# A chunked RWKV-7 recurrence: 64-row building products in one go, level masks applied at the accumulator, chunk loop written out

### Which function is being tuned?

```python
def step(S, inp):
    r_t, k_t, v_t, d_t, kk_t, a_t = inp
    sk = jnp.einsum('bhij,bhj->bhi', S, kk_t)
    S = (S * d_t[:, :, None, :] - sk[..., :, None] * (kk_t * a_t)[:, :, None, :]
         + v_t[..., :, None] * k_t[:, :, None, :])
    return S, jnp.einsum('bhij,bhj->bhi', S, r_t)

S0 = jnp.zeros((B, H, N, N), jnp.float32)
_, out = lax.scan(step, S0, seq)
```

### Which lines change?

The block-diagonal copies of beta and kappa become one tile `BK`, in which each half of 64 partitions holds both side by side, and `AR` holds alpha and rho side by side. `within` multiplies them with contractions over 64 rows, one half to bank 0 and one to bank 1, in place of ab, ak and rm. The masks that pick what is wanted are applied on 64-row parts as VectorE takes the results out. N is no longer masked per level: the whole N is multiplied with X, and the level's mask, transposed once at the start, is applied when VectorE takes the product out to `Pm`. ScalarE now does the copy of Y and builds `BK` and `AR`. BK is transposed once in place of two tiles. The transposes and w are put between the two products of the levels 1 to 3. The next chunk's `within` stands behind each u of this chunk, its `begin` and `masks` on VectorE ahead of and between this chunk's `carry`. `RM` has two buffers, and `U` and `Wm` have their own. All chunk loops are written out. In the diff, lines taken out of the engines' programs are left away; they are in the function above.

```diff
...
@@ -431,26 +431,28 @@
...
-    names = ["bdA", "bdB", "bdK", "bdV", "N", "AK", "RM", "btok", "ktok", "vtok", "X", "Y", "Pm", "ST"]
-    B = [{n: take() for n in names + [f"lev{i + 1}" for i in range(LEVELS)]} for g in range(NG)]
-    for s in B:
-        s["Wm"], s["U"] = s["Pm"], s["X"]
+    names = ["bdA", "BK", "AR", "bdV", "N", "AK", "RM0", "RM1", "btok", "ktok", "vtok", "X", "U", "Y", "Pm", "Wm", "ST"]
+    B = [{n: take() for n in names} for g in range(NG)]
+    turned_masks = [take(), take()]
     bk = [[k.bank[4 * g + i][:, :].rearrange("p (q c) -> p q c", q=GRP) for i in range(4)] for g in range(NG)]
     ident = k.c("ident")
     over = lambda m: m.rearrange("p (q c) -> p q c", q=1).to_broadcast([P, GRP, m.shape[1]])
-    strict = over(k.c("strict"))
+    strict = k.c("strict")
+    part = [slice(64 * e, 64 * e + 64) for e in range(2)]
+    half = lambda x, e, f: x[part[e], :, part[f]]
+    low = lambda m, e, f: m[part[e], part[f]].rearrange("p (q c) -> p q c", q=1).to_broadcast([64, GRP, CH])
     levm = k.c("lev").rearrange("p (l c) -> p l c", l=6)
-    lev = [over(levm[:, l, :]) for l in range(6)]
-    incl = k.c("incl").rearrange("p (q c) -> p q c", q=1).to_broadcast([P, 2 * GRP, CH])
+    lev0 = over(levm[:, 0, :])
+    levT = [over(turned_masks[l // 4][:, l % 4, :]) for l in range(LEVELS)]
     idn = over(ident)
     both = (0, 1)
+    C = range(NCH)
+    at = lambda c, g: 2 * c + g + 1
+    per = lambda n, c, g: n * at(c, g)
+    lat = lambda c, l, g, n=LEVELS: 2 * n * c + 2 * l + g + 1
+    mix = lambda s, c: s[f"RM{c % 2}"].rearrange("p q c -> p (q c)").rearrange("p (i q c) -> p i q c", i=2, c=CH)
 
     with nc.Block() as block:
...
         @block.tensor
         def _(pe):
             def four(bank, lhs, rhs, sem, width=P, add=None):
@@ -467,212 +469,275 @@
                     last = pe.transpose(bank[:, q, :], src[:, q, :], ident)
                 last.then_inc(sem, 1)
 
-            with pe.Fori(0, NCH) as c:
+            def within(c, g):
+                s = B[g]
+                pe.wait_ge(S["built_key"], per(6, c, g))
+                if c:
+                    pe.wait_ge(S["w_sb"], at(c - 1, g))
+                    pe.wait_ge(S["y_end"], at(c - 1, g))
+                else:
+                    pe.wait_ge(S["mask_copied"], 2)
+                for q in range(GRP):
+                    for e in both:
+                        last = pe.matmul(bk[g][e][:, q, :], s["BK"][part[e], q, :], s["AR"][part[e], q, :],
+                                         start=True, stop=True)
+                        if q == GRP - 1:
+                            last.then_inc(S[f"st{e}"], 1)
+
+            for l in range(LEVELS):
+                last = pe.transpose(bk[0][l // 4][:, l % 4, :], levm[:, l + 1, :], ident)
+            last.then_inc(S["masks"], 1)
+            for g in both:
+                within(0, g)
+            for c in C:
                 for g in both:
...
+                    pe.wait_ge(S["y1"], at(c, g))
+                    if c:
+                        pe.wait_ge(S["out"], at(c - 1, g))
+                    turn(bk[g][2], B[g]["Y"], S["ty"])
                 for l in range(LEVELS):
                     for g in both:
                         s = B[g]
...
                         if l == 0:
...
+                            pe.wait_ge(S["x1"], at(c, g))
+                            if c:
+                                pe.wait_ge(S["sum"], at(c - 1, g))
                         else:
...
+                            pe.wait_ge(S["x"], lat(c, l - 1, g, LEVELS - 1))
+                        four(bk[g][3], lambda q: s["N"][:, q, :], lambda q: s["X"][:, q, :], S["p"])
                         if l > 0:
...
+                            if l == 1:
+                                pe.wait_ge(S["kmask"], per(2, c, g))
+                                pe.wait_ge(S["rmask"], per(4, c, g))
+                            turn(bk[g][1], s["X"], S["yt"])
                     for g in both:
                         s = B[g]
...
+                        if l == 1:
+                            turn(bk[g][0], s["BK"], S["ts"])
+                        if l == 2:
+                            pe.wait_ge(S["btok"], per(2, c, g))
+                            pe.wait_ge(S["ktok"], per(2, c, g))
+                            pe.wait_ge(S["built_v"], per(2, c, g))
+                            turn(bk[g][0], s["bdV"], S["tv"])
+                        if l == 3:
+                            pe.wait_ge(S["vtok"], at(c, g))
+                            pe.wait_ge(S["built_bd"], per(2, c, g))
+                            if c:
+                                pe.wait_ge(S["state"], at(c - 1, g))
+                            four(bk[g][0], lambda q: s["bdA"][:, q, :], lambda q: s["ST"][:, q, :], S["w"],
+                                 add=[(lambda q: s["AK"][:, q, :], lambda q: s["vtok"][:, q, :])])
+                    for g in both:
+                        s = B[g]
+                        pe.wait_ge(S["p_sb"], lat(c, l, g))
+                        if l > 0:
+                            pe.wait_ge(S["y_sb"], lat(c, l - 1, g, LEVELS - 1))
                         if l < LEVELS - 1:
...
+                            four(bk[g][2], lambda q: s["Y"][:, q, :], lambda q: s["Pm"][:, q, :], S["xp"])
                         else:
                             four(bk[g][1], lambda q: s["Pm"][:, q, :], lambda q: s["Y"][:, q, :], S["py"])
                 for g in both:
...
+                    s = B[g]
+                    pe.wait_ge(S["w_sb"], at(c, g))
+                    pe.wait_ge(S["y_end"], at(c, g))
+                    four(bk[g][3], lambda q: s["Y"][:, q, :], lambda q: s["Wm"][:, q, :], S["u"])
+                    if c + 1 < NCH:
+                        within(c + 1, g)
                 for g in both:
...
+                    s = B[g]
+                    rc = lambda q, g=g: rho[:, GRP * g + q, c * CH:(c + 1) * CH]
+                    rmv = mix(s, c)
+                    ob = k.bank[4 * g + 2][:, 0:GRP * CH].rearrange("p (q c) -> p q c", c=CH)
+                    pe.wait_ge(S["u_sb"], at(c, g))
+                    four(bk[g][3], lambda q: s["btok"][:, q, :], lambda q: s["U"][:, q, :], S["ds"],
+                         add=[(lambda q: s["ktok"][:, q, :], lambda q: s["vtok"][:, q, :])])
                     four(ob, lambda q: s["ST"][:, q, :], rc, S["o"], width=CH,
...
+                         add=[(lambda q: s["U"][:, q, :], lambda q: rmv[:, 0, q, :]),
+                              (lambda q: s["vtok"][:, q, :], lambda q: rmv[:, 1, q, :])])
 
         @block.vector
         def _(dve):
+            def build(c, g):
+                if c:
+                    dve.wait_ge(S["w"], at(c - 1, g))
+                for e in both:
+                    dve.tensor_copy(half(B[g]["bdA"], e, e), alp[part[e], GRP * g:GRP * g + GRP, c * CH:(c + 1) * CH]
+                                    ).then_inc(S["built_bd"], 1)
+
+            def begin(c, g):
+                s = B[g]
+                if c:
+                    dve.wait_ge(S["py"], at(c - 1, g))
+                for e in both:
+                    dve.wait_ge(S[f"st{e}"], at(c, g))
+                    dve.tensor_tensor(half(s["N"], e, e), half(bk[g][e], e, 0), low(strict, e, e),
+                                      ALU.mult).then_inc(S["nmask"], 1)
+                dve.wait_ge(S["nmask"], per(2, c, g))
+                if c:
+                    dve.wait_ge(S["u"], at(c - 1, g))
+                dve.tensor_tensor(s["Y"], s["N"], lev0, ALU.mult).then_inc(S["first"], 1)
+                dve.wait_ge(S["first"], at(c, g))
+                dve.tensor_tensor(s["Y"], idn, s["Y"], ALU.subtract).then_inc(S["y1"], 1)
+
+            def masks(c, g):
+                s = B[g]
+                if c:
+                    dve.wait_ge(S["w"], at(c - 1, g))
+                if c > 1:
+                    dve.wait_ge(S["o"], at(c - 2, g))
+                for e in both:
+                    dve.tensor_tensor(half(s["AK"], 1 - e, e), half(bk[g][e], 1 - e, 0), low(strict, 1 - e, 1 - e),
+                                      ALU.mult).then_inc(S["kmask"], 1)
+                    for i in both:
+                        rows = e if i == 0 else 1 - e
+                        incl = k.c("incl")[part[rows], :].rearrange("p (q c) -> p q c", q=1).to_broadcast([64, GRP, CH])
+                        dve.tensor_tensor(mix(s, c)[part[rows], i, :, :], half(bk[g][e], rows, 1), incl,
+                                          ALU.mult).then_inc(S["rmask"], 1)
+
+            def inner(c, l, g):
+                dve.wait_ge(S["p"], lat(c, l, g))
+                if l:
+                    dve.wait_ge(S["xp"], lat(c, l - 1, g, LEVELS - 1))
+                elif c:
+                    dve.wait_ge(S["py"], at(c - 1, g))
+                dve.tensor_tensor(B[g]["Pm"], bk[g][3], levT[l], ALU.mult).then_inc(S["p_sb"], 1)
+
+            def update(c, l, g):
+                s = B[g]
```

(216 more changed lines are left out.)

26 lines of the change are left out of this document (removed).

### What does the profiler show before the change?

The page is one execution under the profiler, slowest core; times in us unless marked ns, Lnnn a source line. Parts: engine busy times, 40 slices in busy tenths (PEclk is TensorE's granted clock), DMA queues, the critical chain, the costliest instruction groups (busy, mean ns, idle before and its releaser), DMA issues. The chain is left out here.

```text
span 2642.6 us, 38861 instructions
## 1 busy us (share of the span) xinstructions
PE 2387.9 (90%) x13209; PEld 1816.9 (69%) x13209; DVE 1520.2 (58%) x2389; ACT 1134.2 (43%) x1696; POOL 228.2 (9%) x248
## 2 busy tenths in 40 slices
PE   7998999999979999969997899389999999999928
PEld 3446999996358888834655544378988898898813
DVE  6653555554344442231017772388998999899832
ACT  7301222222024442101003671178888888888810
POOL 0002333340000000010000000200000000000020
PEclk9999999999789999979998899589999999999959
DMA  3110000002012222222232000299999999999741
GB/s 148 64 64 0 1 0 0 0 0 119 0 64 95 95 97 95 79 95 97 87 106 78 1 1 0 79 367 352 365 352 352 351 368 338 361 360 363 280 151 64
DMA packets 97886, 389.20 MB, mean 147 GB/s; under 512 B 11489, under 2 KB 12001, under 8 KB 93665
## 3 DMA queue, kind: packets, MB, share of 16 engines
q1 hardware_dynamic: 91904, 367.95, 38.0%
q0 software_dynamic: 5920, 20.46, 2.1%
HBM read 374.20 MB, written 12.07 MB: 146 GB/s over the span
## 5 line engine op out<-in xcount | busy, mean ns | idle before, releaser
L2011 DVE TENSOR_TENSOR moe_lo<-moe_raw,moe_hi 128x1024 fp32r<-128x1024 f32 x506 | 605.6, 1222 | 85.9 <-ACT moe_hi L1965 83.6
L1965 ACT ACTIVATE moe_hi<-moe_raw 128x1024 fp32r<-128x1024 f32 x506 | 532.6, 1059 | 126.4 <-PE bank L1956 64.6
L1938 PE MATMUL bank<-moe_hi,moe_gh 128*128 128x256 f32 x1320 | 377.0, 286 | 24.2 <-DVE moe_h L2020 16.1
L1939 PE MATMUL bank<-moe_lo,moe_gh 128*128 128x256 f32 x1320 | 372.4, 282 | 0.0
L1940 PE MATMUL bank<-moe_hi,moe_gl 128*128 128x256 f32 x1320 | 372.0, 282 | 0.0
L1938 PEld LDWEIGHTS bank<-moe_hi,moe_gh 128*128 128x128 f32 x1320 | 250.2, 190 | 30.9 <-DVE moe_h L2020 21.9
L1939 PEld LDWEIGHTS bank<-moe_lo,moe_gh 128*128 128x128 f32 x1320 | 250.3, 190 | 0.6
L1940 PEld LDWEIGHTS bank<-moe_hi,moe_gl 128*128 128x128 f32 x1320 | 250.3, 190 | 0.0
L1000 DVE TENSOR_TENSOR ffn_lo<-ffn_raw,ffn_hi 128x1024 fp32r<-128x1024 f32 x66 | 80.9, 1226 | 206.7 <-ACT ffn_hi L971 206.7
L461 PE MATMUL bank<-slot_a 128*128 128x128 f32 (+1 forms) x1216 | 161.6, 278 | 0.0
L971 ACT ACTIVATE ffn_hi<-ffn_raw 128x1024 fp32r<-128x1024 f32 x66 | 70.0, 1061 | 194.2 <-PE bank L947 104.6
(11 more groups left out here) (326 smaller groups left out, 4113.9 us busy)
## 6 DMA issues: line engine op xcount, KB each, us to landing
moe_raw<-in_m_up SPq DMA_DIRECT2D x341, 512.0 KB, 5.9
moe_raw<-in_m_down SPq DMA_DIRECT2D x165, 512.0 KB, 6.4
ffn_raw<-in_w_up SPq DMA_DIRECT2D x44, 512.0 KB, 3.5
slot_a<-in_w_rkv SPq DMA_DIRECT2D x6, 2048.0 KB, 8.0
ffn_raw<-in_w_down SPq DMA_DIRECT2D x22, 512.0 KB, 3.4
rows_y<-moe_y POOLq DMA_DIRECT2D x15, 512.0 KB, 6.9
slot_b<-in_w_kv SPq DMA_DIRECT2D x6, 1024.0 KB, 4.8
slot_a<-in_w_o_a SPq DMA_DIRECT2D x2, 2048.0 KB, 10.8
```

Of the source, the lines that this page charges most:

```text
L1938: pe.matmul(out, gh[:, cols], wh[:, w], start=first, stop=False)
L1939: pe.matmul(out, gh[:, cols], wl[:, w], start=False, stop=False)
L1965: act.activation(hi[u % RING][:, :], raw[u % RING][:, :], ACT.Copy).then_inc(s["hi"], 1)
L2011: dve.tensor_tensor(lo[u % RING][:, :], raw[u % RING][:, :], f32(hi[u % RING][:, :]), ALU.subtract).then_inc(s["lo"], 1)
```

### What were the times without the change?

| | |
|---|---|
| time, median of 3 runs | 2645.83 us (2644.58 to 2649.13) |
| the profiled execution | 2644.26 us, span 2642.6 us |
| TensorE matmul busy | 2387.9 us (90%), 13209 instructions |
| TensorE weight load busy | 1816.9 us (69%) |
| VectorE busy | 1520.2 us (58%) |
| ScalarE busy | 1134.2 us (43%) |
| GpSimd busy | 228.2 us (9%) |
| the recurrence | from about 231 to 631 us of the span |

### What was expected?

TensorE's instruction count was taken to bound the recurrence: 4.5 us off and 0.5 us back bring the chunk from 49.0 to about 45.0 us, 8 x 4.0 = 32 us, less about 1 us at the start, giving 2615 us, range 2603 to 2631.

### Faster or slower?

Run time went down by 1.8%.

The kernel went from 2645.93 us to 2600.36 us (2595.85 to 2605.16), both medians of four runs, 45.6 us less; the ratio is 0.9821 with an interval of 0.9808 to 0.9833. The profiled execution has a span of 2599.1 us, against 2642.6.

What follows compares the result with a forecast made beforehand.

Steps and rivals of the forecast that it cites:

- 4.5 us off for 40 instructions: In each recurrence chunk, 20 fewer TensorE instructions per group, 40 per chunk, at 0.112 us each: 4.5 us less.
- the 0.5 us given back for waits on VectorE: At a chunk's end, TensorE may wait for VectorE's next begin, masks and the carry; 0.5 us a chunk allowed.
- the overlap of the 64-row products: In the building products, 64-row products may overlap in pairs, worth up to 1 us a chunk more.
- the start, counted as 1 us: At the start, turning the masks costs about 1 us, taken off the 32 us gain.
- VectorE can take the masks of the levels and the next chunk's beginning within about 27 us: In a chunk, VectorE takes accumulator masks at 0.69 us each; its sum stays near 27 us, far below 42.
- its subtraction from the identity: VectorE's two 1.65 us subtractions per chunk should fall to about 0.69 us once GpSimd has no masks left.
- A level of the inversion stays at 4.67 us: In a chunk, a level with its 40 TensorE instructions is expected to stay at 4.67 us.
- Written-out code might be fetched too slowly: Some 3,000 written-out TensorE instructions fetched too slowly: 5 us of stalls per chunk, 2655 us; slower overall given 0.04.

### Why was the prediction right in direction and too small?

The forecast was a gain of 31 us: 8 chunks of 45.0 us in place of 49.0 (4.5 us off for 40 instructions, 0.5 us back for waits at the chunk's end), less 1 us at the start. The gain was 45.6 us, from chunks of 42.30 us, with 8.7 us more than before lost at the two ends of the recurrence. Three steps of the sum failed: the 0.5 us given back for waits on VectorE, which did not come; the overlap of the 64-row products, named but counted as nothing; and the start, counted as 1 us. The first two made the forecast gain too small and the third made it too large, so the total missed by less than its terms did, and that part is luck. The main cause of the measured gain: TensorE is the full engine of the recurrence, and a chunk asks 40 instructions less of it, at the same granted clock. With forty idle transposes per chunk put back into the changed kernel the chunk went from 42.30 to 46.66 us and the kernel to 2633.70 us, so those 40 are 4.36 of the 6.68 us per chunk (48.98 before, 42.30 after).

Point by point:

- *TensorE sets the pace, and what counts is its number of instructions: 40 fewer, 4.5 us a chunk.* Right: 4.36 us measured, and TensorE is busy for 42.18 of 42.30 us. The price of 0.112 us per instruction was a little below the two figures given for it (16 in 1.9 us is 0.119, a level's 40 in 4.67 us is 0.117); the 40 put back cost 0.109 us each.
- *VectorE can take the masks of the levels and the next chunk's beginning within about 27 us.* Right: 26.9 us, with 0.69 us per mask at the accumulator and 0.42 us per half-width mask; its subtraction from the identity fell from 1.65 to 0.69 us as foretold.
- *The 64-row products may overlap in pairs, up to 1 us a chunk more.* The size was right and the step failed: it was kept out of the sum as a possibility. With neighbours on different halves of the partitions 16 instructions took 1.09 us; with the halves one after the other they took 1.64 us and the chunk 43.39 us, so the alternating order is 1.09 us a chunk. The whole recurrence was 6.9 us longer without it. Neighbours then also write the same bank, and no run parts the half from the bank. The Trainium skill, TensorE: Matmul & The Clock Gate, "Part 3: Packing small matmuls — row/col tiling", says that a weight load overlaps running matmuls when it goes to another row group, and that such tiles run side by side; the trace agrees in kind, with a factor of 1.5 (1.64 to 1.09 us) for two halves.
- *The end of the chunk gives 0.5 us back, since TensorE must wait for VectorE's begin, masks and carry.* Wrong in sign. Before, a chunk of 416 instructions at 0.1113 us (8 in 0.89 us) left 48.98 - 46.30 = 2.7 us over; after, 344 at that price and the paired ones at 2.18 us leave 42.30 - 38.29 - 2.18 = 1.8 us over. TensorE waits less than before, not more. Between the last transposes and the first level 1.2 us was lost before and 0.4 us after, and after the change the waits there are for ScalarE's copies: VectorE's begin is done some 6 us earlier. In a whole chunk TensorE is idle for 0.12 us where it was 0.9. With the next chunk's beginning put back behind this one's end, and the same instructions, the chunk took 50.67 us and the kernel 2659.33 us. There 5.6 us a chunk were waits for VectorE, and TensorE was busy for 44.8 us in place of 42.18, at a mean granted clock of 0.93. I had taken the overlap for something that might cost; in that order of VectorE's work it is what lets the smaller number of instructions become time at all.
- *A level of the inversion stays at 4.67 us.* Slightly high: level 1 took 5.47 us with 8 transposes added to it (0.89 us), so 4.58 us without them.
- *About 1 us is lost at the start.* Wrong by 7.7 us: it counted the turning of the masks and no waits. Taken as 8 periods plus the rest, the recurrence before was 391.8 + 10.7 us and after 338.4 + 19.4 us. In the first chunk nothing overlaps: TensorE waits for ScalarE's builds and VectorE's masks, the granted clock falls to 1.2 GHz and stays there until 256 us, and the levels 0 and 1 take 16.1 us in place of 9.35. In the kernel before, TensorE also waited 6.8 us at the start, but then worked on with hardly a gap, and its clock was full from 241 us on. With the waits of the changed kernel filled by idle transposes the clock was full from 241 us on, those levels took 12.0 us, and the recurrence was 3.3 us shorter.
- *Written-out code might be fetched too slowly.* It was not: the kernel before with only its loops written out took 2640.90 us, with chunks of 48.71 us in place of 48.98.

So per chunk 6.68 us = 4.36 (fewer instructions) + 1.09 (pairing) + 0.27 (loops written out) + 0.96 left over. That last part is a remainder and was not taken apart by a run of its own; the traces place most of it. About 0.56 us is at the border, where 0.96 us was lost in the kernel before with its loops written out and 0.40 us after the change. About 0.28 us is in the 64-row products, of which 16 took 1.64 us even with the halves one after the other, in place of 1.78 us at 0.1113 us each. The chunks gained 2.7 us each more than forecast, 21 us in all, and 7.7 us of that was lost again at the ends.

### What carries over to other kernels?

Where one engine is full, count its instructions in a steady stretch and price them from the same stretch: that term came out to 3%. But ask whether enough work of the full engine is left to cover its waits for the others, since the same smaller program without the overlap was slower than the old one (2659.33 us). Count the first and the last pass of a pipelined loop by themselves: what the overlap hides in the middle is bare there, and here TensorE paid for its waits a second time in lower clock, 4.1 us in the first chunk. Where one reordering changes two things, as here the halves and the banks, it takes a second run to say which one pays.

### What did the runs show of the hardware?

- Products of 64 rows whose neighbours use different halves of the partitions and different banks took 0.068 us per instruction (1.09 us for 16), and 0.103 us (1.64 us for 16) when neighbours used the same half and the same bank.
- With the next chunk's beginning behind this one's end, the granted clock was 0.50 of full, 1.2 GHz, from 448 to 450 us, after two waits of 1.81 and 1.70 us, rose to 0.96 between 452 and 454 us, and was 0.50 again from 454 to 456 us, after a third wait of 2.09 us; the chunk's mean was 0.93. In the first chunk of the changed kernel, with TensorE busy for 3.76 and 2.56 us of the two stretches of 5 us between 241 and 251 us, it stayed at half until 256 us.
- With the chunk loops of the kernel before written out, the two waits of its weight loads ahead of the first level were 0.56 and 0.54 us, against 0.75 and 0.62 us with loops over a register, and the chunk 48.71 against 48.98 us.
- Stages with unchanged code differed by up to 4.9 us between traces (the gate took 121.2 to 124.4 us, the stage between the dense layer and the experts 598.5 to 603.4 us), more than some of the effects sought here.
